# GpSimd issues the loads for the column sums, and the tile loop's orders on ScalarE and VectorE are changed

### What does this kernel compute?

```python
mod = c_act @ w_ada + b_ada                      # sh1, sc1, gt1, sh2, sc2, gt2: the "column sums"
h = rms_norm(x, g_mix) * (1 + sc1) + sh1
cv, cg, q, k, v, og, a_low = split(h @ w_in)
y_conv = silu(layer_norm(causal_conv31(cv * sigmoid(cg))))
log_a = log_sigmoid(a_low @ w_a2 + b_a2) / 16
o = gated_linear_attention(q, k, v, log_a)       # S_t = diag(exp(log_a_t)) S_(t-1) + k_t^T v_t
y_gla = rms_norm(o) * silu(og)
x = x + gt1 * (concat(y_conv, y_gla) @ w_out)
h = rms_norm(x, g_ffn) * (1 + sc2) + sh2
x = x + gt2 * ((silu(h @ w_gate) * (h @ w_up)) @ w_ffn_out)
return rms_norm(x, g_final) * (1 + scf) + shf    # scf, shf = c_act @ w_ada_final + b_ada_final
```

### What was edited?

- The loads of `ada` leave SyncE's queue for GpSimd's, where they stand between its own loads and wait for the same steps as before; the first ones wait for `wka` to have landed.
- In a tile ScalarE makes xn's high part, then `e_at` and `e_dec`, then the next tile's squares, then `e_hi`, then the rest of the row scale. Before, squares and row scale stood ahead of `e_at`, and xn's high part behind `e_dec`.
- VectorE makes `e_ka` first, then `la_lo`, then the low part of the next xt; xn's low part comes ahead of `e_lo` and the accumulation steps behind it. The two steps that stood in tile 0 stand in tile 1, and the sum of sh2 on TensorE moves from tile 1 to tile 2.
- The four loads of `wv` follow xn6, xn8, xn10 and xn11, where they followed xn3, xn5, xn7 and xn9.

```diff
--- before.py
+++ after.py
@@ -94,18 +94,15 @@
 LATE = ["sh2", "sc2", "gt1", "gt2", "scf", "shf"]
 BESIDE_OWN = {3 * k + 1: [("sh2", k)] for k in range(6)}
 GT1_LATE = 1
-BESIDE_TILE = ({0: [("sh2", 6), ("sh2", 7)], 2: [("sc2", 0), ("sc2", 1)], 3: [("sc2", 2), ("sc2", 3)], 4: [("sc2", 4), ("sc2", 5)],
+BESIDE_TILE = ({1: [("sh2", 6), ("sh2", 7)], 2: [("sc2", 0), ("sc2", 1)], 3: [("sc2", 2), ("sc2", 3)], 4: [("sc2", 4), ("sc2", 5)],
                 5: [("sc2", 6)], 6: [("sc2", 7)]} | {i: [("gt1", i - 8)] for i in range(8, PT)} | {7: [], PT: [("gt1", 6)]})
 BESIDE_OUT = [("gt1", k) for k in range(KD - GT1_LATE, KD)]
 BESIDE_FFN = {m * 6 + j: [(LATE[3 + m], 2 * j), (LATE[3 + m], 2 * j + 1)] for m in range(3) for j in range(KD // 2)}
 
-FREED = ([(n + AHEAD + RAW, s) for n in sorted(BESIDE_OWN) for s in BESIDE_OWN[n]]
-         + [(PLACE[f"xn{i - 1}"] + RAW if i else PLACE["xt2"], s) for i in sorted(BESIDE_TILE) for s in BESIDE_TILE[i]]
-         + [(PLACE["ga0"], s) for s in BESIDE_OUT]
-         + [(PLACE[f"dn{f}"] + 3 + RAW, s) for f in sorted(BESIDE_FFN) for s in BESIDE_FFN[f]])
-SUMS = [s for _, s in FREED]
-
-WV_AFTER = ["xn3", "xn5", "xn7", "xn9"]
+SUMS = ([s for n in sorted(BESIDE_OWN) for s in BESIDE_OWN[n]] + [s for i in sorted(BESIDE_TILE) for s in BESIDE_TILE[i]]
+        + BESIDE_OUT + [s for f in sorted(BESIDE_FFN) for s in BESIDE_FFN[f]])
+
+WV_AFTER = ["xn6", "xn8", "xn10", "xn11"]
 WV_PART = KD // len(WV_AFTER)
 
 
@@ -117,7 +114,7 @@
 
 
 CONV_AT = {2: 0, 3: 1, 4: 2, 5: 3}
-SUM_SH2, SUM_SC2, MEAN_AT, SQUARES_AT, NORM_AT = 1, 7, 8, 11, 12
+SUM_SH2, SUM_SC2, MEAN_AT, SQUARES_AT, NORM_AT = 2, 7, 8, 11, 12
 
 
 VECS = [("c", KD), ("sh1", KD), ("sc1", KD), ("sh2", KD), ("sc2", KD), ("g_mix", KD), ("g_ffn", KD), ("conv_b", CT),
@@ -481,14 +478,6 @@
                     split(sp, STREAM[n - RAW])
                 sp.dma_start(raw[:, n % RAW], source(name)).then_inc(loaded[n % RAW], 16)
 
-            def matrices(s):
-
-                m, k = SUMS[s]
-                if s >= 2:
-                    before = SUMS[s - 2]
-                    ada_v.wait(sp, f"{before[0]}{before[1]}")
-                sp.dma_start(ada[:, s % 2], d_ada[2 + LATE.index(m), k]).then_inc(ada_in[s % 2], 16)
-
             sp.dma_start(vecs[:], d_vecs).then_inc(vecs_in, 16)
             sp.dma_start(xo[:], d_xo).then_inc(xo_in, 16)
             for m, name in enumerate(M01):
@@ -508,9 +497,6 @@
             for n in range(3, RAW):
                 stream(STREAM[n])
             sp.dma_start(wka[:], d_wka).then_inc(wka_in, 16)
-            for s in range(2):
-                matrices(s)
-            following = 2
             for n in range(RAW, len(STREAM)):
                 stream(STREAM[n])
                 if STREAM[n] in WV_AFTER:
@@ -518,10 +504,6 @@
                     part = WV_AFTER.index(STREAM[n])
                     k = slice(part * WV_PART, (part + 1) * WV_PART)
                     sp.dma_start(wv[:, k], d_wv[:, k]).then_inc(wv_in, 16)
-                while following < len(SUMS) and FREED[following - 2][0] <= n:
-                    matrices(following)
-                    following += 1
-            assert following == len(SUMS)
             for name, n, columns in (("0", 0, slice(0, D)), ("10", 1, half(0)), ("11", 1, half(1))):
                 out_v.wait(sp, name)
                 sp.dma_start(d_out[chunk(n), columns], e_out[:, n, columns]).then_inc(out_done, 16)
@@ -530,6 +512,15 @@
 
         @block.gpsimd
         def _(pool):
+            def matrices(first, end):
+
+                for s in range(first, end):
+                    m, k = SUMS[s]
+                    if s >= 2:
+                        before = SUMS[s - 2]
+                        ada_v.wait(pool, f"{before[0]}{before[1]}")
+                    pool.dma_start(ada[:, s % 2], d_ada[2 + LATE.index(m), k]).then_inc(ada_in[s % 2], 16)
+
             zero_p.done(pool.memset(qd[:], 0.0), "qd")
             zero_p.done(pool.memset(u[:, :, TH:UW], 0.0), "u")
 
@@ -541,10 +532,15 @@
             m0_p.wait(pool, f"sh1-{KD // 2 - 1}")
             zero_p.done(pool.memset(ql[:], 0.0), "ql")
 
+            pool.wait_ge(wka_in, 16)
+            matrices(0, 4)
             zero_p.wait(pool, "u")
             for j in range(CT):
                 proj_v.wait(pool, f"cv{j}")
                 pool.dma_start(d_u[j * P:(j + 1) * P, :], u[:, j]).then_inc(u_out, 16)
+                if j in (0, 2):
+                    matrices(4 + j // 2, 5 + j // 2)
+            matrices(6, 8)
             pool.wait_ge(u_out, 16 * CT)
             gl_p.wait(pool, "diag1")
             for j in range(CT):
@@ -554,10 +550,14 @@
                 for g in range(SH):
                     of = d_u[j * P:(j + 1) * P, g:g + XW].rearrange("(q c) t -> c q t", c=GROUP)
                     pool.dma_start(xs[g * GROUP:(g + 1) * GROUP], of).then_inc(xs_in, 16)
+                matrices(8, 12) if j == 0 else matrices(10 + 2 * j, 12 + 2 * j)
+            out = len(SUMS) - len(LATE[3:]) * KD
+            matrices(18, out + 2)
 
             for k in range(1, KD, 2):
                 h2_a.wait(pool, f"hi{k}")
                 h2_p.done(pool.tensor_tensor(h2_lo[:, k], h2t[:, k % 4], h2_hi[:, k].bitcast(F32), ALU.subtract), f"lo{k}")
+            matrices(out + 2, len(SUMS))
             row_v.wait(pool, "gf")
             for n, h in QUARTER[:-1]:
                 x2_v.wait(pool, f"x{n}{h}")
@@ -762,11 +762,8 @@
                     if j >= 2:
                         act.wait_ge(ep_r, j)
                     act.activation(la_hi[:, j % 2], e_la[:, j % 2], ACT.Copy).then_inc(e_gh, 1)
-                for name in {PT - 1: ["og0"], PT: ["og1", "og2"]}.get(i, []):
+                for name in {PT - 1: ["og0"], PT: ["og1", "og2"]}.get(i, [f"xn{i}"] * (i < PT - 1)):
                     first_part(name)
-                if i + 1 < PT:
-                    for part in range(2):
-                        earlier_rstd(i + 1, part)
                 if i < PT:
                     act.wait_ge(ep_t, i + 1)
                     if i:
@@ -778,13 +775,15 @@
                     if j >= 2:
                         act.wait_ge(ev_sum, j - 1)
                     act.activation(e_dec[:, j % 2], bank[2][:, 0:DK], ACT.Exp).then_inc(e_e, 1)
-                if i < PT - 1:
-                    first_part(f"xn{i}")
+                if i + 1 < PT:
+                    earlier_rstd(i + 1, 0)
                 if 1 <= i <= PT:
                     act.wait_ge(ev_k, j + 1)
                     if j >= 2:
                         through(act, f"xn{j - 2}")
                     act.activation(e_hi[:, j % 2], e_dec[:, j % 2], ACT.Copy).then_inc(e_h, 1)
+                if i + 1 < PT:
+                    earlier_rstd(i + 1, 1)
                 if i - 1 in CONV_AT:
                     take_convolution(CONV_AT[i - 1])
                 if i == MEAN_AT:
@@ -1157,14 +1156,8 @@
                 j = i - 1
                 if 2 <= i <= PT:
                     earlier_gate(j)
-                if i + 1 < PT:
-                    second_part(f"xt{i + 1}")
-                if 1 <= i <= PT:
-                    dve.wait_ge(e_gh, i)
-                    ev_g.wait(dve, "la", j)
-                    if j >= 2:
-                        dve.wait_ge(ep_r, j)
-                    dve.tensor_tensor(la_lo[:, j % 2], e_la[:, j % 2], la_hi[:, j % 2].bitcast(F32), ALU.subtract).then_inc(ev_gl, 1)
+                if i == 0:
+                    second_part("xt1")
                 if i < PT:
                     e_sq.wait(dve, "rstd", i)
                     through(dve, f"xt{i}")
@@ -1175,6 +1168,14 @@
                         gain_v.wait(dve, "cb")
                     dve.scalar_tensor_tensor(e_ka[:, i % 2], bank[i % 2][:, 0:KA], e_rstd[:, i:i + 1], cb[:],
                                              ALU.mult, ALU.add).then_inc(ev_ka, 1)
+                if 1 <= i <= PT:
+                    dve.wait_ge(e_gh, i)
+                    ev_g.wait(dve, "la", j)
+                    if j >= 2:
+                        dve.wait_ge(ep_r, j)
+                    dve.tensor_tensor(la_lo[:, j % 2], e_la[:, j % 2], la_hi[:, j % 2].bitcast(F32), ALU.subtract).then_inc(ev_gl, 1)
+                if 0 < i < PT - 1:
+                    second_part(f"xt{i + 1}")
                 if i == 0:
                     earlier_low(0)
                     own_picks(0, 5)
@@ -1186,8 +1187,6 @@
                     gl_a.wait(dve, "ecum")
                     qd_v.done(dve.tensor_tensor(qd[:], qd[:], g_ecum[:].rearrange("p (a o t) -> p a o t", a=A, o=1)
                                                 .to_broadcast([P, A, 2, C]), ALU.mult), "qd")
-                if i == SUM_SH2 + 1:
-                    second_shift()
                 if i == SUM_SC2 + 1:
                     second_gain()
                 if i == SQUARES_AT - 1:
@@ -1198,6 +1197,8 @@
                     conv_norm(1)
                 if 0 < i < PT:
                     earlier_low(i)
+                if i == SUM_SH2:
```

(22 more changed lines are left out.)

### What does the profiler show before the change?

How to read it: one execution, slowest core, us unless ns; L and a number is a source line. 1 busy time by engine, 2 the same in 40 slices (tenths; PEclk the granted TensorE clock), 3 DMA queues, 4 the chain that set the end, 5 groups by cost and what they waited for, 6 DMA issues and landing times.

```text
span 534.4 us, 10103 instructions; the slowest of 8 cores (524.6 to 534.4 us)
## 1 busy us (share of the span) xinstructions
PE 453.9 (85%) x3272; PEld 408.8 (77%) x3272; DVE 360.5 (67%) x504; ACT 274.2 (51%) x474; POOL 33.7 (6%) x43
## 2 busy tenths in 40 slices
PE   1629999975967798968898988899999999999991
PEld 1429999865846677868798857899999999999990
DVE  0797789686645445757775574778677775876537
ACT  2246799444344346667657534734535354453514
POOL 0162000010101100000000000200000000000003
PEclk9999999995879989999998989999999999999996
DMA  8999757639168745434545861399879977876302
GB/s 218 337 295 335 243 175 253 209 114 275 55 167 246 187 159 198 156 121 145 212 160 196 277 247 67 119 312 306 291 199 299 322 241 232 282 278 198 119 1 79
DMA packets 31203, 111.22 MB, mean 208 GB/s; under 512 B 3792, under 2 KB 4528, under 8 KB 30896
## 3 DMA queue, kind: packets, MB, share of 16 engines
q1 hardware_dynamic: 29200, 103.98, 59.7%
q0 software_dynamic: 960, 2.92, 2.2%
q10 hardware_dynamic: 992, 3.67, 2.0%
HBM read 108.92 MB, written 1.64 MB: 207 GB/s over the span
## 4 chain that ended last, share of the span: by engine, by line
PE 57%; DMA 14%; DVE 10%; ACT 8%; issue 7%; POOL 1%; SPq 1%; DVEq 1%; ACTq 0%; POOLq 0%
PE bank L1754 22%; PE bank L1382 8%; PE bank L1384 8%; PE bank L1383 8%; DMA xs<-uscr 5%; DMA ada<-ada 5%; PE bank L1611 3%; DMA raw<-xn 3%; DVE lo L902 2%; PE bank L1559 2%; DMA ada_sb<-ada 1%; DVE acc L917 1%; ACT hi L579 1%; DVE pacc L1079 1%; POOL xs L556 1%
## 5 line engine op out<-in xcount | busy, mean ns | idle before, releaser
L902 DVE TENSOR_TENSOR lo<-raw,hi 128x1024 fp32r<-128x1024 f32 x109 | 130.8, 1220 | 63.3 <-ACT hi L579 63.1
L579 ACT ACTIVATE hi<-raw 128x1024 fp32r<-128x1024 f32 x109 | 111.8, 1048 | 52.0 <-PE bank L1384 46.9
L1754 PE MATMUL bank<-h_hi,hi 128*128 128x256 f32 x352 | 98.4, 279 | 2.0 <-DVE h_lo L1307 1.7
L1754 PE MATMUL bank<-h_hi,lo 128*128 128x256 f32 x352 | 97.9, 278 | 0.0
L1754 PE MATMUL bank<-h_lo,hi 128*128 128x256 f32 x352 | 97.9, 278 | 0.0
L1754 PEld LDWEIGHTS bank<-h_hi,hi 128*128 128x128 f32 x352 | 66.1, 188 | 3.6 <-issue 2.5
L1754 PEld LDWEIGHTS bank<-h_lo,hi 128*128 128x128 f32 x352 | 66.6, 189 | 0.9
L1754 PEld LDWEIGHTS bank<-h_hi,lo 128*128 128x128 f32 x352 | 66.1, 188 | 0.0
L1079 DVE SCALAR_TENSOR_TENSOR pacc<-ada_sb,cact,pacc 128x1024 f32<-128x1024 f32 x42 | 53.8, 1280 | 3.5 <-DMA ada_sb<-ada 2.2
L1382 PE MATMUL bank<-h_hi,hi 128*128 128x256 f32 (+1 forms) x136 | 41.9, 308 | 4.2 <-ACT sog L815 2.2
L1383 PE MATMUL bank<-h_lo,hi 128*128 128x256 f32 (+1 forms) x136 | 41.1, 302 | 0.0
(11 more groups left out here) (233 smaller groups left out, 936.5 us busy)
## 6 DMA issues: line engine op xcount, KB each, us to landing
ada_sb<-ada SPq DMA_DIRECT2D x48, 512.0 KB, 5.4
raw<-wfi SPq DMA_DIRECT2D x44, 512.0 KB, 5.2
raw<-wfo SPq DMA_DIRECT2D x22, 512.0 KB, 5.4
raw<-win SPq DMA_DIRECT2D x21, 512.0 KB, 6.1
ada<-ada SPq DMA_DIRECT2D x16, 512.0 KB, 6.8
raw<-xt SPq DMA_DIRECT2D x14, 512.0 KB, 5.0
raw<-xn SPq DMA_DIRECT2D x14, 512.0 KB, 5.2
raw<-wout SPq DMA_DIRECT2D x8, 512.0 KB, 6.4
```

Of the source, the lines that this page charges most:

```text
L579: act.activation(hi[:, n % SPLIT], raw[:, n % RAW], ACT.Copy).then_inc(split_hi, 1)
L902: dve.tensor_tensor(lo[:, n % SPLIT], of, less, ALU.subtract).then_inc(split_lo, 1)
L1754: ins = pe.matmul(bank[f % 3][:, o:o + OWN], w_part[:, s, c], h_part[:, k], start=o == k == n == 0, stop=k == KD - 1 and n == 2, skip_grou ...
```

### What were the times without the change?

| what | before |
|---|---|
| time, median of 3 runs | 534.78 us |
| the profiled execution's own time, its span | 535.98 us, 534.4 us |
| PE, DVE, ACT busy, share of the span | 85%, 67%, 51% |
| GpSimd (POOL) busy | 33.7 us, 6% |
| DMA of GpSimd (software_dynamic), of SyncE's main queue | 2.92 MB, 103.98 MB |
| own projections, 60 to 100 us: PE busy | 39.79 us |
| tile loop's stretch, 100 to 290 us: PE busy | 153.24 us |
| its tile 1, 107.5 to 125.3 us: PE busy, DVE busy | 9.30 us, 13.68 us |
| the rest, 300 to 535 us: PE busy | 216.69 us |

### Did it help?

The edit cost 2.8% of the run time.

The changed kernel takes 550.04 us (median of 4 runs, 548.67 to 551.72), the kernel before beside it 535.88 us: ratio 1.0277, 95% interval 1.0183 to 1.0371. It is slower by some 14 us, where 519 us were forecast. Measured again in two later calls, on two different chips, the ratio was 1.0247 (1.0167 to 1.0327) and 1.0306 (1.0267 to 1.0345).

A forecast was written before the change was run, and what follows sets the result against it. TensorE was taken as not full in the tile loop, waiting for e_ka and e_at, and as the bound from 300 us on. 534.8 - 6 - 8 - 3 - 2 + 3 = 519 us, range 507 to 528.

The forecast's parts named there:

- The forecast's terms for the loop: Tile loop: tile 1's longest e_ka wait 6 us less, e_at waits 8, other e_ka waits 3, higher clock 2.
- part of which was idle anyway: Start: first ada load waits for wka, VectorE's first step comes some 6 us later; 3 us more.
- Less idling may also raise the granted clock in these tiles: 2 us: Tile loop: with fewer waits TensorE's granted clock may rise, 2 us less.
- From 300 us on TensorE stays the bound, nothing changes: After the tile loop, FFN included: TensorE still sets the time, no gain or loss counted.
- The way to the slower side that the forecast named: Matrices delay xs, late first step holds own projections 6 us, loop gain 11 us: 542 us, just over 1% slower.

### Why was the prediction wrong?

**The gain was there, in about the size forecast.** The forecast took away TensorE's waits for e_ka (the scaled projection of a tile) and e_at (its gate's input) in the tile loop. They fell from 14.0 and 12.2 us to 1.3 and 1.7 us. With VectorE's first step for the column sums moved behind the late load, and the rest of the code as in the changed kernel, the kernel took 515.48 us in the run whose cores kept their clock, against 533.52 us before on the same chip: 18 us of gain. The forecast's terms for the loop were 6 + 8 + 3 + 2 = 19 us. By difference most of it came with the move of the loads: the new orders with all loads left in SyncE's queue gained some 4 us (531 us in two of four runs against 535).

**The start was mis-sized.** The forecast saw that the first matrix load, now behind the load of the weights wka, would make VectorE's first step some 6 us late, and counted 3 us, as "part of which was idle anyway". The step came 8.3 us later (51.2 to 59.5 us) with a wait of 7.47 us, and TensorE, which needs the next VectorE result, stood still for 6.6 us. Where no low clock followed, 16 cores of the changed kernel took 518.7 us (median), and 30 of the kernel with the later step 510.2 us: the standstill costs 8.5 us. The old kernel with only its first two loads late gives the same: 536.4 us for its 16 cores that kept their clock against 528.2 us for 50 of the kernel before on that chip, 8 us. By the slowest core it was 546.49 against 533.52 us, 13 us, in the one run whose cores all kept 0.946 or more.

**The step that failed is the clock.** "Less idling may also raise the granted clock in these tiles: 2 us" had the wrong sign in the changed kernel. All its cores ran at 0.81 from 68 to about 230 us, and four of eight again in the FFN, which the forecast had left unchanged ("From 300 us on TensorE stays the bound, nothing changes"). Without the standstill the term does have its sign: in the profiled runs the clock from 100 to 160 us was 0.94 with the later step, 0.81 in the kernel before. What the low clock cost is read from the cores of the changed kernel over all its 16 runs on record: the 16 cores with a mean clock of 0.96 to 0.98 took 518.7 us (median), the 42 at 0.90 to 0.93, for the most part low in the first stretch alone, 528.8 us, and the 70 at 0.85 to 0.88, low in both, 546.4 us. The first stretch costs some 10 us, the FFN another 18: 28 us that the forecast had at minus 2. By medians of cores the way from old to new is 527.9 (106 cores of the kernel before that kept their clock) - 17.7 (loop and loads) + 8.5 (standstill) + 10.1 (first stretch) + 17.6 (FFN) = 546.4 us, and the slowest core, which is what is timed, lies a few us above that in either kernel.

**The main cause of the measured outcome** is in two parts. The matrix load that came too late for VectorE's first step ate the gain: the standstill with the low stretch behind it costs 18.6 us against 17.7 us gained. The low clock in the FFN, 17.6 us, then puts the kernel above the old one. The runs show the parts one by one. The changed kernel takes 547.9 and 549.1 us (medians on two chips); in its one run of 16 in which no pair of cores had the mean of a low FFN it took 534.47 us, which is the time of the kernel before, 534.96 us; a pair low in the first stretch alone, by its mean of 0.92, set that time. With the first step moved, or with the first two loads issued 10 us earlier, it takes 527.5 and 533.4 us (medians), though one to three pairs are still low in most runs, and it takes 515.5 and 518.3 us in the one run of each without a low pair.

That the late load brings the first low stretch is shown on chips on which the kernel before keeps its clock: in the three profiles of the changed kernel all eight cores are at 0.81 to 0.84 from 68 to 80 us and at 0.81 to 100 us, and in the two profiles without the standstill all eight are at 1.00 there. It is neither strictly needed nor enough. On another chip, on which the kernel before takes 554 us, all eight cores were at 0.81 from 56 to 68 us with the step moved and TensorE busy throughout; and in one run each of the two kernels without the standstill cores 4 to 7 had means of 0.815 to 0.853. The old kernel with the same standstill stayed at 1.00 behind it in the run that was profiled. Whether that difference to the changed kernel lies in its loads or in the single run was not tried.

Why the clock is low in the FFN stays open. By the means of single runs at least one pair of cores was low there in 15 of 16 runs of the changed kernel (35 of 64 pairs). Without the standstill a pair was low somewhere in 9 of 11 runs (14 of 44 pairs), in the kernel before in 2 of 14 (3 of 56).

The Trainium skill, TensorE: Matmul & The Clock Gate, Part 1, tells of a peak-current limiter that takes a whole die to 13/16 of its clock, within about 5 to 20 us after a third core of it starts dense matmuls. The value agrees with the 0.81 (13/16 = 0.8125) in these traces, and so does the time, some 7 us behind the restart at 61 us. Its reach does not: four dense cores of a die ran through the whole FFN at 1.00 in the kernel before, and here pairs of cores fell, 2 and 3 without 0 and 1. The measurement decides.

**The way to the slower side that the forecast named** had two halves, for 542 us in all. Matrices ahead of xs (the shifted input of the convolutions) in GpSimd's queue, 4 us for each of three loads, did not come: xs landed in 4.6 us instead of 7.5 us, and TensorE's wait for it, 5.7 us before, is gone. A later first step that holds up the core's own projections by 6 us did come, as the standstill of 6.6 us. The clock was in neither half.

### What carries over to other kernels?

A load that moves to another queue keeps its waits on paper but gets a new start: look at its first use first, and ask whether another engine stands behind that use. With all eight cores dense, as here, a standstill that all of them share can cost more than its length: 6.6 us of it were followed by 160 us at 0.81. So compare the granted clock of every later stretch before any waits are counted, and give the clock a term of its own in the forecast, with either sign: here 2 us of gain were forecast and 28 us were lost. Look for where the slowest core falls behind, too: here it was still 8 us ahead of the old kernel at the start of the FFN.

### What did the runs show of the hardware?

- The granted clock has a third value, 0.81, beside 0.50 and 1.00, which lasts for 100 us and more, and cores 0 and 1, 2 and 3, 4 and 5, 6 and 7 take it in pairs: in the FFN of the changed kernel's first profile 2 and 3 are at 0.81 from 340 to about 490 us, 0 and 1 at 1.00.
- Whether a pair falls in the FFN goes, in these traces, with how close together its two cores begin it. Taken from each core's own first instruction, in the eight profiles from chips on which the kernel before keeps its clock, the pairs that fell began 0.5, 1.0, 1.1, 1.6, 1.8 and 2.9 us apart; the 26 pairs that did not began 2.6 us or more apart. In the kernel before all eight begin within 10.0 us of each other (325.7 to 335.7 us), in the changed one within 4.4 us (324.2 to 328.6 us). This is a coincidence seen in the traces; the traces don't say how far apart the first instructions of two cores lie, and no run shifted one core against the other, so the cause of the FFN's low stretch stays open.
- Chips differ: the kernel before took 533.5 to 535.9 us (medians) in three calls and 554.48 us in a fourth, on a chip where the clock goes up and down between 0.81 and 1.00 in the dense stretches of both kernels profiled there. The changed kernel with the later first step was the faster one on both: 534.08 against 554.48 us there, and 527.53 against 533.52 us elsewhere.
